# Three PSUM copies ahead of the last three square passes in ScalarE's order

## The diff under test

The wait for the last product of the narrow weights (`misc`) and the three copies out of PSUM move into a function, which ScalarE calls inside the loop over the square passes, behind the fifth, rather than behind the eighth.

```diff
+            def first_copies():
+                on.wait_ge(*last("misc"))
+                copy(FT[0:16, :], PS[0:16, 2:4, :].rearrange("p a c -> p (a c)")).then_inc(*f_copied.up())
+                for b, (name, dst) in enumerate((("ka", KAT), ("va", VAT))):
+                    copy(dst[:, :], PS[:, b, 0:BAND]).then_inc(*band_copied.up(name))
...
             for t in range(NT):
                 on.wait_ge(*xtok_in[t % 4].of(t))
                 act.activation(XTOK[:, t % 4, :], XTOK[:, t % 4, :], ACT.Square, accum_out=SSQ[:, t:t + 1]).then_inc(*squared.up(t))
-            on.wait_ge(*last("misc"))
-            copy(FT[0:16, :], PS[0:16, 2:4, :].rearrange("p a c -> p (a c)")).then_inc(*f_copied.up())
-            for b, (name, dst) in enumerate((("ka", KAT), ("va", VAT))):
-                copy(dst[:, :], PS[:, b, 0:BAND]).then_inc(*band_copied.up(name))
+                if t == 4:
+                    first_copies()
```

## The computation

```python
def rms_norm(x, g):
    x32 = x.astype(jnp.float32)
    y = x32 * lax.rsqrt(jnp.mean(jnp.square(x32), axis=-1, keepdims=True) + RMS_EPS)
    return (y * g.astype(jnp.float32)).astype(x.dtype)
...
        u = rms_norm(h, g_mix[i])
        z = u @ w_in[i]
        q_a, k_a, v_a, q_b, k_b, v_b, f_b, gate_logits = jnp.split(z, SPLIT_POINTS, axis=-1)
        y_a = sliding_window_attention(q_a, k_a, v_a, swa_sinks[i]) @ w_br_swa[i]
        y_b = forgetting_attention(q_b, k_b, v_b, f_b + b_forget[i]) @ w_br_fox[i]
```

## Baseline

| | us |
|---|---|
| median of 3 runs | 472.35 (472.08 to 473.48) |
| the profiled execution, its own time | 468.59 |
| its span, slowest core (1) | 466.0 |
| spans of cores 0 to 7 | 465.9, 466.0, 462.3, 465.8, 464.0, 460.0, 463.4, 461.3 |
| TensorE busy, share of core 1's span | 446.0, 96% |
| ScalarE busy, share of core 1's span | 240.8, 52% |
| core 1: copies to FT, KAT, VAT | 1.00, 0.46, 0.46 |
| core 1: one square pass, and the read of its sum | 1.06, 0.19 |
| TensorE's wait for the copy to FT, cores 0, 1, 2, 3, 5 | 3.4, 3.8, 3.0, 2.0, 0.7 |

### One profiled run, no edit

The page is one execution under the profiler, slowest core; times in us unless marked ns, Lnnn a source line. Parts: engine busy times, 40 slices in busy tenths (PEclk is TensorE's granted clock), DMA queues, the critical chain, the costliest instruction groups (busy, mean ns, idle before and its releaser), DMA issues.

```text
span 466.0 us, 7497 instructions; the slowest of 8 cores (460.0 to 466.0 us)
## 1 busy us (share of the span) xinstructions
PE 446.0 (96%) x3176; PEld 401.3 (86%) x3176; DVE 275.9 (59%) x394; ACT 240.8 (52%) x354; POOL 54.3 (12%) x51
## 2 busy tenths in 40 slices
PE   7999699999999999999999999999999999999895
PEld 3777588987777869889999889999999899989884
DVE  2740077865211287966231889988857762668781
ACT  4744511545343497875340876766655742561361
POOL 0024320000020222434100000000000000005300
PEclk9999899999999999999999999999999999999987
DMA  7979504760000643544858969899898888877861
GB/s 216 328 236 316 177 0 138 213 194 0 1 0 1 202 155 104 173 136 142 250 165 290 293 196 266 274 267 273 264 282 264 258 254 267 251 252 227 270 192 45
DMA packets 25536, 91.26 MB, mean 196 GB/s; under 512 B 3016, under 2 KB 3032, under 8 KB 25376
## 3 DMA queue, kind: packets, MB, share of 16 engines
q1 hardware_dynamic: 23472, 83.40, 58.1%
q0 software_dynamic: 1888, 7.35, 5.5%
q10 hardware_dynamic: 144, 0.04, 0.1%
HBM read 90.26 MB, written 0.52 MB: 195 GB/s over the span
## 4 chain that ended last, share of the span: by engine, by line
PE 60%; DVE 12%; DMA 11%; ACT 8%; issue 6%; POOL 1%; SPq 0%; POOLq 0%; DVEq 0%
PE PS L469 19%; PE PS L480 8%; PE PS L470 7%; PE PS L446 5%; PE PS L447 4%; DMA XRAW<-in_xt 4%; PE PS L448 4%; DMA XTOK<-in_xtok 4%; DVE LOW L1043 3%; DMA RAW<-in_w 3%; ACT HIGH L778 2%; PE PS L473 2%; PE PS L723 2%; DVE WIN L1350 1%; DVE SQR L1095 1%
## 5 line engine op out<-in xcount | busy, mean ns | idle before, releaser
L1043 DVE TENSOR_TENSOR LOW<-RAW,HIGH 128x1024 fp32r<-128x1024 f32 (+1 forms) x108 | 128.4, 1212 | 33.8 <-ACT HIGH L778 33.6
L778 ACT ACTIVATE HIGH<-RAW 128x1024 fp32r<-128x1024 f32 (+1 forms) x108 | 110.5, 1038 | 59.4 <-DMA RAW<-in_w 58.7
L469 PE MATMUL PS<-ACT_A,HIGH 128*128 128x288 f32 x392 | 98.7, 340 | 2.0 <-DVE ACT_A L1305 1.1
L470 PE MATMUL PS<-ACT_A,LOW 128*128 128x144 f32 x392 | 89.9, 229 | 0.0
L469 PEld LDWEIGHTS PS<-ACT_A,HIGH 128*128 128x128 f32 x392 | 73.6, 188 | 3.8 <-issue 3.2
L470 PEld LDWEIGHTS PS<-ACT_A,LOW 128*128 128x128 f32 x392 | 74.8, 191 | 0.1
L469 PE MATMUL PS<-HID,HIGH 128*128 128x288 f32 x248 | 60.8, 339 | 0.9 <-DVE LOW L1043 0.9
L470 PE MATMUL PS<-HID,LOW 128*128 128x144 f32 x248 | 56.9, 229 | 0.0
L469 PEld LDWEIGHTS PS<-HID,HIGH 128*128 128x128 f32 x248 | 46.6, 188 | 1.2 <-DVE LOW L1043 1.2
L470 PEld LDWEIGHTS PS<-HID,LOW 128*128 128x128 f32 x248 | 47.3, 191 | 0.0
L1201 DVE TENSOR_REDUCE SM<-PS 128x1 f32<-128x384 f32 (+1 forms) x18 | 16.0, 888 | 35.6 <-PE PS L627 28.1
(11 more groups left out here) (251 smaller groups left out, 736.1 us busy)
## 6 DMA issues: line engine op xcount, KB each, us to landing
RAW<-in_w SPq DMA_DIRECT2D x148, 512.0 KB, 5.3
XTOK<-in_xtok POOLq DMA_DIRECT2D x8, 512.0 KB, 7.4
XRAW<-in_xt SPq DMA_DIRECT2D x7, 512.0 KB, 12.5
CONSTR_RAW<-in_constr POOLq DMA_DIRECT2D x1, 1164.0 KB, 11.5
RAW<-in_misc SPq DMA_DIRECT2D x4, 264.0 KB, 10.4
H<-in_xt POOLq DMA_DIRECT2D x1, 576.0 KB, 8.4
XRAW<-in_xt SPq DMA_DIRECT2D x2, 256.0 KB, 5.8
GAIN_OUT<-in_gain_out POOLq DMA_DIRECT2D x1, 512.0 KB, 8.1
```

Source lines behind the costliest of these rows:

```text
L469: pe.matmul(both, high, mv, start=first, stop=False)
L470: ins = pe.matmul(low_o, low, mv[:, 0:T], start=False, stop=False)
L778: return act.activation(dst, src, ACT.Copy, **more)
L1043: return dve.tensor_tensor(dst, src, hi.bitcast(F32), ALU.subtract)
```

## On the chip

The edit saved 0.51% of the run time.

| | before, us | after, us |
|---|---|---|
| median of 7 runs each | 472.71 (472.08 to 473.76) | 470.25 (469.81 to 497.81) |
| the profiled execution, its own time | 468.59 | 470.05 |
| its span, slowest core | 466.0 (core 1) | 467.4 (core 4) |
| mean granted clock, lowest and highest core of that execution | 0.984 to 1.000 | 0.956 to 0.964 |
| last matmul of the long-range attention's values (PE L723) starts, mean of the 8 cores | 234.7 | 232.7 |

The change makes the kernel faster by 0.5%: the ratio is 0.9949, 95% interval 0.9926 to 0.9971, or 2.5 us between the medians. The 497.81 is one disturbed execution, which the ratio leaves out. The two profiled executions compare badly as wholes, since the one of before ran 4 us under its median, and at a higher clock than the one of after; stretch by stretch they can be read.

A forecast was written before the change was run, and what follows sets the result against it. The prediction took TensorE to bound the kernel where the change acts; removing some 3.4 us of wait on the slowest core from 472.35 us gave 469.0 us, 8 times in 10 between 466.4 and 471.8.

The forecast's parts named there:

- The copy stood behind squares it did not need: ScalarE's order, core 1: forget-logits copy, its data released at 44.10 us, began at 49.62 behind three squares; TensorE stood 3.84 us.
- The copy would start as the fifth square ends, with about 0.6 us to spare for TensorE: Core 1: copies start at 44.31 us, all three end near 46.2, before TensorE arrives at 46.83; the wait goes.
- The eighth square and the root stay where they are, and nothing is given back there: Core 1: eighth square starts at 48.56 us, root stays near 50.07 to 51.75, TensorE wants it at about 52.3.
- The forecast's route to a loss, 474 us: Cores with late TensorE: copies wait, hold back last squares, root comes late, TensorE stops before row spread, clock lost: 474 us.
- The clock lost after TensorE's wait comes back too: Core 1, 50 to 56 us: granted clock 0.72 after the stand, about 1.6 us lost, should go with the stand.
- Behind this point the engines move up with TensorE: After the root and row spread: the engines hang on TensorE and move up with it; no separate size given.
- The sum for the slowest core, 3.4 us: Whole kernel: slowest core gains some 3.4 us, read from core 0, which waited 3.4 us and had no clock dip.
- The base: Whole kernel: the time of 472.35 us from which the forecast took some 3.4 us, giving 469.0 us.

## Review

### Why the prediction was right, and where a step and a size were off

The main cause of the measured outcome is that TensorE no longer waits for ScalarE's copy of the forget logits. That wait was 2.0 to 3.8 us on the cores 0 to 4, 6 and 7 of the profile of before (0.7 on core 5) and is zero on every core after. From TensorE's first need of a PSUM bank which that copy empties to its spread of the root over the partitions (the row spread) the eight cores took 6.3 to 11.0 us before, 9.1 on the mean, and 5.4 us each after. With the logits' copy alone moved the kernel took 465.0 us against 468.98; with the key and value copies alone moved it took 469.41, and the wait stood at 2.2 to 4.5 us.

*The copy stood behind squares it did not need.* Right. On core 1 of the profile of before its data were released near 44.1 us and it began at 49.62. After the change it begins when the last narrow chunk is released. The Trainium skill, "PSUM — Partial Sum Buffer", section "Engine vs sequencer instructions", says that ScalarE's queue is a strict FIFO. By that rule the copy could start only behind the eighth square, and the trace agrees: the read of that square's sum stands at 49.52, the copy at 49.62.

*The copy would start as the fifth square ends, with about 0.6 us to spare for TensorE.* Right in what it brings, off in what binds: on seven of the eight cores of the profile after the copy waited for TensorE's release. On core 4 the fifth square had ended at 46.3 and the copy waited 1.64 us more, until 47.95. It ended at 48.97, 1.54 us ahead of TensorE's first need at 50.51. The forecast's 0.6 us counted all three copies; TensorE needs only the first. Release and need are both TensorE's, twelve products apart, so the margin stays where TensorE is late.

*The eighth square and the root stay where they are, and nothing is given back there.* This step missed. It was argued from core 1, where TensorE was early and the eighth square waited for its transfer. Where TensorE is late, the copies wait for it and the last three squares wait with them: core 4's eighth square began at 51.69, behind the copies and not behind its transfer (50.17 in the profile of before, an execution in which TensorE was also 1.4 us earlier), its root ended at 54.86, and the row spread began at 55.95. The slack held, 1.1 us on every core. It is real and finite: with the copies ahead of all eight squares the root ended at 63.75, TensorE waited 9.48 us and the one execution took 476.29 us. The forecast's route to a loss, 474 us, was therefore a true mechanism, which stops 1.1 us short behind the fifth square. And the root can bind without it: when the change was run again, core 3 got its eighth tile late, at 51.53, and TensorE, which no longer waited for the copy, stood 2.23 us ahead of the row spread. There a part of the gain was given back.

*The clock lost after TensorE's wait comes back too.* Right, in its size as well. From 50 to 56 us core 1 had a granted clock of 0.72 before, and from the end of its wait to the row spread it took 7.16 us, where core 0, at full clock, took 5.57: 1.6 us, as forecast. After the change all cores have 1.00 from 44 to 56 us. With the copies put back six cores were below full clock from 50 to 56 us, the lowest at 0.50, 14 matmuls in 6 us.

*Behind this point the engines move up with TensorE.* Right. On the mean of the eight cores the row spread began at 57.2 us before and at 55.2 after, and the last product of the attention's values at 234.7 and 232.7: the 2.0 us were kept.

*The sum for the slowest core, 3.4 us.* Core by core the local gains came as forecast: from the first need to the row spread core 0 took 3.5 us less (3.4 forecast), core 1 5.6 (5.4) and core 3 3.7 (3.6). As the gain of the whole kernel the term is mis-sized, and on the two occasions it fell on different sides. It was read from core 0 of one execution, which waited 3.4 us and lost no clock. Which core is slowest changes from one execution to the next, and in both profiles of the old order it was one that had both the wait and a lower clock: core 1 of before waited 3.8 us and had 0.86 from 44 to 56 us, core 0 of the kernel with the copies put back waited 3.3 us and had 0.88 there. When the change was run again, on a chip where the mean clock was 0.992 before and 0.993 after, the mean over the cores' spans fell by 2.7 us (463.4 to 460.7) and the slowest span by 4.1 (466.9 to 462.8), the time by 4.4 us (469.24 to 464.85). In the first comparison it fell by only 2.5 us, to 470.25. There the kernel after ran at a mean clock of 0.960. Its granted clock was 0.81 to 0.84 from 20 to 30 us on all eight cores, ahead of anything the change moves, and TensorE came to its first need of a drained bank at 49.7 us on the mean of the cores, against 48.1 in the profile of before. From the end of the attention to its own end its slowest core needed 233.9 us, against 229.8 when the change was run again: about 4 us, with stretches at 0.81 in which TensorE never stopped. The same program did not show this on the other occasion, and a part of it stands ahead of the change, so the order of the copies alone does not bring it.

*The base.* The sum was taken from 472.35 us, the timed median, but the waits from a profile that ran in 468.59. The forecast of 469.0 and the 470.25 measured differ by 1.25 us, less than the 3.5 us between occasions (472.7 against 469.2 for the kernel before). That they lie so near is in part luck: the forecast left out two things that pull opposite ways, a gain above 3.4 us where the clock stays high, and a low clock that set in ahead of the change.

*What stays open.* No record here has the clock of the kernel before in the executions of the first comparison. So that the gain there was 2.5 us and not 4.4 because the kernel after met the low clock more than the one before is argued from the rows, not shown; nor is it shown that the chip decides it.

### What to carry to other kernels

Where an engine waits for a copy, compare the time when the copy's data were ready with the time when it started: a gap filled with other work of the copying engine is an order to be changed, and the piece to move is only the copy that the waiting engine needs. Before moving it, follow the work that is pushed back to its own consumer, on a core where the release comes late as well, because an engine that works in order makes everything behind the moved copy wait for that copy's input. An engine that waits no more comes sooner to its next wait, so look for that one too. Read the gain over all cores and several executions, since the time is that of the slowest, and a wait on a core that also loses clock is worth more than its length (5.6 us for a wait of 3.8 here).

### What the runs showed of the hardware that was not expected

- Occasions differ: the same kernel before had medians of 472.71, 468.98 and 469.24 us on three of them, the last two on two different chips.
- On the first of them the kernel after had a granted clock of 0.81 to 0.84 on all eight cores from 20 to 30 us, 0.81 on all eight from 244 to 250, and 0.81 on one die and 0.85 on the other from 396 to 416 us, with TensorE busy throughout; the same program on another occasion had 1.00 in all three.
- The longer wait of TensorE did not bring the lower clock: core 0 of the profile of before waited 3.4 us and kept 1.00 from 50 to 56 us, core 3 waited 2.0 us and had 0.72 in that stretch.
